# Expert weights in whole matrix rows: a ring of exactly one matrix, and gate and up in 3.7 MB transfers

## What was changed

**The walk.** An expert's hidden columns are no longer cut into four steps of gate, up and down. Gate is done whole, k by k: for each of the 8 slices of the contraction all 3584 columns, for all 3 groups. The partial sums of all of them stay in PSUM, in six banks: `row(b)` for b = 0 to 2 has columns 0 to 2047 (four times 512) of group b, for b = 3 to 5 columns 2048 to 3583 (four times 384). Then up in the same way in the same banks, each after silu has emptied it, and then down, 28 chunks in 7 units, summed up in banks 6, 7 and 0. `y_e` is written once per expert (`copy_y`), not added to three times.

**The ring.** `raw`, `w_hi` and `w_lo` now lie one behind the other, and `ring` takes their place: 8 x 3584 floats in a partition, exactly one matrix. Gate and up come in 4 transfers each, two rows of the matrix per partition, which are 28 KB contiguous, 3.7 MB in all. Down comes in 7 transfers of 4 rows per partition, 16 KB contiguous, 2.1 MB. Each load waits until the parts of the ring that it overwrites have been used; TensorE waits for a whole transfer.

**Small moves.** The maximum of the experts' token counts (`most`) is taken before the first expert's tokens are gathered. The stores of `y_sent` stand behind the first up transfer, the loads of `x_rows` behind the second.

```diff
-STEPS = 4
-WIDE = 1024
+ROUNDS = ((0, 512), (2048, 384))
 LANES = 32
 GROUPS = 3
+ROWS = len(ROUNDS) * GROUPS
 CAPACITY = GROUPS * LANES
...
-PER_EXPERT = 42
-RING = 14
+DOWN_UNIT = 4
+DOWN_CHUNKS = D_E // P
+DOWN_UNITS = DOWN_CHUNKS // DOWN_UNIT
+COUNTED = 2 * (KC - 1) + DOWN_UNITS
...
-            deep = mb("deep", [P, RING - RAW, UNIT])
+            ring = mb("ring", [P, KC * D_E])
...
-            e_silu = mb("e_silu", [P, GROUPS, 256])
-            e_hid = mb("e_hid", [P, GROUPS, 256])
-            eT = mb("eT", [P, STEPS, GROUPS, KC, LANES])
+            e_hid = mb("e_hid", [P, GROUPS * D_E // 4])
+            eT = mb("eT", [P, DOWN_CHUNKS, CAPACITY])
...
+        def row(b):
+
+            col, n = ROUNDS[b // GROUPS]
+            at = GROUPS * col // 4 + (b % GROUPS) * n
+            return col, n, at, b % GROUPS
+
+        def gate_up_unit(k):
+            return ring[:, k * D_E:(k + 1) * D_E]
+
+        def gate_up_pair(k):
+            return ring[:, (k - 1) * D_E:(k + 1) * D_E].rearrange("p (k n) -> p k n", k=2)
+
+        def down_unit(q):
+            return ring[:, q * DOWN_UNIT * D:(q + 1) * DOWN_UNIT * D]
+
+        def under(size_above, k, size):
+
+            return ((k + 1) * size - 1) // size_above
 
...
-        GATE, UP = 0, 3
-        down_at = ((6, 0), (7, 0), (5, 256))
-        down_end = (20, 32, 42)
+        down_banks = (6, 7, 0)
...
-            def load_ring(k, src, i, half):
-
-                first = isinstance(i, int) and i == 0
-                if not first or half or k >= RING:
-                    sp.wait_ge(ring_used, i * PER_EXPERT + (MOE_UNITS * half + k - RING + 1))
-                elif k < RAW:
-                    sp.wait_ge(lo_ready, MOE_U + k - RAW + 1)
+            def load_gate(k, src, i, half):
+
+                if isinstance(i, int) and i == 0 and not half:
+                    need = under(UNIT, k, D_E)
+                    sp.wait_ge(lo_ready, MOE_U - RAW + min(need + 1, RAW))
+                    if need >= RAW:
+                        sp.wait_ge(unit_used, MOE_U - SPLIT + min((need - RAW) // 2 + 1, SPLIT))
                 else:
-                    sp.wait_ge(unit_used, MOE_U - SPLIT + min((k - RAW) // 2 + 1, SPLIT))
-                sp.dma_start(ring(k).rearrange("p (a b) -> p a b", a=src.shape[1]), src).then_inc(ring_landed[k % RING], 16)
+                    sp.wait_ge(ring_used, i * COUNTED + (COUNTED * (EXPERTS * half - 1) + 2 * (KC - 1) + under(DOWN_UNIT * D, k, D_E) + 1))
+                sp.dma_start(gate_up_pair(k), src).then_inc(gate_landed[k // 2], 16)
+
+            def load_up(k, src, i, half):
+
+                if k < KC - 1:
+                    sp.wait_ge(ring_used, i * COUNTED + (COUNTED * EXPERTS * half + k + 1))
+                else:
+                    sp.wait_ge(gate_done, i * ROWS + ROWS * (EXPERTS * half + 1))
+                sp.dma_start(gate_up_pair(k), src).then_inc(up_landed[k // 2], 16)
+
+            def load_down(q, src, i, half):
+
+                k = under(D_E, q, DOWN_UNIT * D)
+                if k < KC - 1:
+                    sp.wait_ge(ring_used, i * COUNTED + (COUNTED * EXPERTS * half + KC - 1 + k + 1))
+                else:
+                    sp.wait_ge(up_done, i * ROWS + ROWS * (EXPERTS * half + 1))
+                sp.dma_start(down_unit(q).rearrange("p (m n) -> p m n", n=D), src).then_inc(down_landed[q], 16)
 
...
-                k = 0
-                for j in range(STEPS + 1):
-                    if j < STEPS - 1:
-                        for w in (eg, eu):
-                            for hf in range(4):
-                                load_ring(k, w[:, 2 * hf:2 * hf + 2, WIDE * j:WIDE * j + WIDE], i, half)
-                                k += 1
-                    elif j < STEPS:
-                        for hf in range(2):
-                            for w in (eg, eu):
-                                load_ring(k, w[:, 4 * hf:4 * hf + 4, WIDE * j:D_E], i, half)
-                                k += 1
-                    if j:
-                        chunks = KC if j < STEPS else KC // 2
-                        ed = moe_w_down[0, bass.ds(i, 1), WIDE * (j - 1):WIDE * (j - 1) + chunks * P, :].rearrange("a (p m) n -> p (a m) n", m=chunks)
-                        for hf in range(chunks // 2):
-                            load_ring(k, ed[:, 2 * hf:2 * hf + 2, :], i, half)
-                            k += 1
-                            if k == 18 and not first:
-                                store_y(i - 1, half)
...
+                for k in range(1, KC, 2):
+                    load_gate(k, eg[:, k - 1:k + 1, :], i, half)
+                for k in range(1, KC, 2):
+                    load_up(k, eu[:, k - 1:k + 1, :], i, half)
+                    if k == 1 and not first:
+                        store_y(i - 1, half)
+                    if k == 3 and not last:
...
+                q = 0
+                for col, n in ROUNDS:
+                    chunks = 4 * n // P
+                    ed = moe_w_down[0, bass.ds(i, 1), col:col + 4 * n, :].rearrange("a (p m) n -> p (a m) n", m=chunks)
+                    for part in range(chunks // DOWN_UNIT):
+                        load_down(q, ed[:, DOWN_UNIT * part:DOWN_UNIT * (part + 1), :], i, half)
+                        q += 1
 
...
+                    for b in range(ROWS):
+                        col, n, at, g = row(b)
+                        act.wait_ge(gate_done, i * ROWS + (ROWS * EXPERTS * half + b + 1))
+                        nc.scalar.activation(e_hid[:, at:at + n], psum[:, b, 0:n], ACT.Silu).then_inc(e_silu_ready, 1)
...
+                def hidden(i, b):
+                    col, n, at, g = row(b)
+                    done = ROWS * EXPERTS * half + b + 1
+                    dve.wait_ge(up_done, i * ROWS + done)
+                    V.tensor_tensor(e_hid[:, at:at + n], e_hid[:, at:at + n], psum[:, b, 0:n], ALU.mult).then_inc(e_hid_ready, 1)
+                    dve.wait_ge(e_hid_ready, i * ROWS + done)
+                    m, chunks = 4 * col // (4 * P), 4 * n // P
+                    V.transpose(eT[:, m:m + chunks, LANES * g:LANES * g + LANES],
+                                e_hid[:, at:at + n].rearrange("p (a m) -> p m a", m=chunks)).then_inc(eT_ready, 1)
+
+                def copy_y(i):
+
+                    dve.wait_ge(ring_used, i * COUNTED + COUNTED * (EXPERTS * half + 1))
+                    if not isinstance(i, int) or i:
+                        dve.wait_ge(y_stored, i * 64 + 64 * (EXPERTS - 1) * half)
+                    elif half:
+                        dve.wait_ge(scatter_done, 4 * half)
+                    V.tensor_copy(y_e[:, 2, :], psum[:, down_banks[2], 0:256])
+                    V.tensor_copy(y_e[:, 0:2, :], psum[:, 6:8, 0:256]).then_inc(y_added, 1)
 
...
+                def project(i, landed, k, order, before_row, done):
+
+                    pe.wait_ge(landed[k // 2], i * 16 + 16 * (e0 + 1))
+                    w = gate_up_unit(k)
+                    for b in order:
+                        col, n, at, g = row(b)
+                        before_row(b)
+                        for t in range(4):
+                            last = M.matmul(psum[LANES * t:LANES * t + LANES, b, 0:n], sel[:, k, LANES * g:LANES * g + LANES],
+                                            w[:, col + n * t:col + n * t + n], start=k == 0, stop=k == KC - 1)
+                        if k == KC - 1:
+                            last.then_inc(done, 1)
+                    if k < KC - 1:
+                        last.then_inc(ring_used, 1)
+
+                def gate(i):
+
+                    def before_row(b):
+                        if b == down_banks[2] and (half or not isinstance(i, int) or i):
+                            pe.wait_ge(y_added, i + e0)
+                        if b == 5 and not half and isinstance(i, int) and i == 0:
+                            pe.wait_ge(most_ready, 1)
+                    project(i, gate_landed, 0, (1, 2, 3, 4, 5, 0), before_row, gate_done)
+                    for k in range(1, KC):
+                        project(i, gate_landed, k, range(ROWS), lambda b: None, gate_done)
+
+                def up(i):
+
+                    def before_row(b):
+                        pe.wait_ge(e_silu_ready, i * ROWS + (ROWS * e0 + b + 1))
+                    project(i, up_landed, 0, range(ROWS), before_row, up_done)
+                    for k in range(1, KC):
+                        project(i, up_landed, k, range(ROWS), lambda b: None, up_done)
+
+                def down(i, units):
+
+                    for q in units:
+                        pe.wait_ge(down_landed[q], i * 16 + 16 * (e0 + 1))
+                        w = down_unit(q).rearrange("p (m n) -> p m n", n=D)
+                        for g, bank in enumerate(down_banks):
+                            for r, (col, n) in enumerate(ROUNDS):
+                                if P * DOWN_UNIT * q == col:
```

(83 more changed lines are left out.)

115 lines of the change are left out of this document (18 added, 97 removed).

## The computation

```
logits = h @ router_w;  top_val, top_idx = top_k(logits, 2);  gate = weights of the two, else 0
a = einsum('nd,edf->nef', xc, w_gate)      # w_gate: 8 x 1024 x 3584
u = einsum('nd,edf->nef', xc, w_up)        # w_up:   8 x 1024 x 3584
hid = silu(a) * u * gate
out = einsum('nef,efd->nd', hid, w_down)   # w_down: 8 x 3584 x 1024
```

## Baseline

| | before |
|---|---|
| three runs, median (lowest to highest) | 1528.81 us (1527.92 to 1530.68) |
| the profiled execution, its own time | 1526.13 us |
| its span, first to last instruction | 1523.8 us |
| mean granted TensorE clock | 0.987 |
| TensorE matmul busy, weight loads busy | 1468.8 us (96%), 1094.0 us (72%) |
| VectorE, ScalarE, GpSimd busy | 465.7, 336.7, 82.3 us |
| chain that ended last | PE 82%, DMA 12%, DVE 2% |
| DMA | 471.52 MB, mean 309 GB/s |

### Its profile

The page is one execution under the profiler, slowest core; times in us unless marked ns, Lnnn a source line. Parts: engine busy times, 40 slices in busy tenths (PEclk is TensorE's granted clock), DMA queues, the critical chain, the costliest instruction groups (busy, mean ns, idle before and its releaser), DMA issues.

```text
span 1523.8 us, 43086 instructions
## 1 busy us (share of the span) xinstructions
PE 1468.8 (96%) x20432; PEld 1094.0 (72%) x20432; DVE 465.7 (31%) x490; ACT 336.7 (22%) x376; POOL 82.3 (5%) x104
## 2 busy tenths in 40 slices
PE   7999899999999989999999999999999999999996
PEld 6999789999889988555555555557666667767754
DVE  4565754454555663102011101111101101111104
ACT  4656544343456653000000000000000000000001
POOL 2010310000101030200000000000000000000100
PEclk9999999999999999999999999999999999999999
DMA  9763366555757338899999999999999999999993
GB/s 331 240 213 134 111 211 232 179 172 166 228 171 247 119 111 315 293 407 411 382 407 410 385 398 411 385 391 410 385 393 411 380 395 410 379 397 411 412 395 140
DMA packets 163103, 471.52 MB, mean 309 GB/s; under 512 B 8477, under 2 KB 67125, under 8 KB 148592
## 3 DMA queue, kind: packets, MB, share of 16 engines
q1 hardware_dynamic: 157472, 449.44, 78.2%
q0 software_dynamic: 5456, 19.34, 3.9%
HBM read 459.99 MB, written 9.04 MB: 308 GB/s over the span
## 4 chain that ended last, share of the span: by engine, by line
PE 82%; DMA 12%; DVE 2%; POOL 1%; SPq 1%; ACT 1%; issue 1%; DVEq 0%; POOLq 0%
PE psum L1677 28%; PE psum L1725 14%; PE psum L283 10%; PE psum L285 10%; PE psum L284 10%; PE psum L1691 5%; DMA raw<-in_moe_w_up 5%; DMA deep<-in_moe_w_gate 3%; DMA deep<-in_moe_w_up 3%; POOL gates L541 1%; SPq L426 1%; DMA raw<-in_w_in 1%; PE psum L1660 1%; PE psum L1421 0%; PE psum L1470 0%
## 5 line engine op out<-in xcount | busy, mean ns | idle before, releaser
L1677 PE MATMUL psum<-deep,sel 128*32 128x256 f32 x6144 | 335.0, 379 | 3.4 <-DMA deep<-in_moe_w_gate 3.4
L1677 PEld LDWEIGHTS psum<-deep,sel 128*32 128x32 f32 x6144 | 208.1, 110 | 127.9 <-issue 3.5
L283 PE MATMUL psum<-xT_hi,w_hi 128*128 128x256 f32 (+1 forms) x800 | 227.7, 285 | 7.9 <-DVE xT_lo L903 7.9
L273 DVE TENSOR_TENSOR w_lo<-raw,w_hi 128x2048 fp32r<-128x2048 f32 (+3 forms) x88 | 197.9, 2254 | 109.3 <-ACT w_hi L266 109.3
L285 PE MATMUL psum<-xT_hi,w_lo 128*128 128x256 f32 (+1 forms) x800 | 225.3, 282 | 0.0
L284 PE MATMUL psum<-xT_lo,w_hi 128*128 128x256 f32 (+1 forms) x800 | 225.3, 282 | 0.0
L266 ACT ACTIVATE w_hi<-raw 128x2048 fp32r<-128x2048 f32 (+3 forms) x88 | 163.5, 1862 | 77.5 <-PE psum L285 66.0
L1677 PE MATMUL psum<-raw,sel 128*32 128x256 f32 x3072 | 170.3, 381 | 1.1 <-DVE sel L1173 1.1
L1725 PE MATMUL psum<-raw,eT 128*32 128x256 f32 x3072 | 169.0, 379 | 0.2 <-DMA raw<-in_moe_w_down 0.2
L1229 DVE TENSOR_TENSOR e_hid<-e_silu,psum 128x768 f32<-128x768 f32 x24 | 22.9, 955 | 465.4 <-issue 300.8
L283 PEld LDWEIGHTS psum<-xT_hi,w_hi 128*128 128x128 f32 (+1 forms) x800 | 151.8, 190 | 9.9 <-DVE xT_lo L903 8.6
(11 more groups left out here) (286 smaller groups left out, 1230.5 us busy)
## 6 DMA issues: line engine op xcount, KB each, us to landing
deep<-in_moe_w_up SPq DMA_DIRECT2D x72, 1024.0 KB, 18.5
deep<-in_moe_w_gate SPq DMA_DIRECT2D x72, 1024.0 KB, 18.5
raw<-in_moe_w_down SPq DMA_DIRECT2D x64, 1024.0 KB, 19.3
deep<-in_moe_w_down SPq DMA_DIRECT2D x48, 1024.0 KB, 17.0
raw<-in_moe_w_gate SPq DMA_DIRECT2D x40, 1024.0 KB, 22.4
raw<-in_moe_w_up SPq DMA_DIRECT2D x40, 1024.0 KB, 19.8
raw<-in_w_in SPq DMA_DIRECT2D x36, 1024.0 KB, 6.4
raw<-in_ffn_w_gate SPq DMA_DIRECT2D x10, 1024.0 KB, 5.5
```

Source lines behind the costliest of these rows:

```text
L273: nc.vector.tensor_tensor(w_lo[0:parts, u % SPLIT, 0:n], raw[0:parts, u % RAW, 0:n], w_hi[0:parts, u % SPLIT, 0:n].bitcast(F32), ALU.subtr ...
L283: nc.tensor.matmul(o, lhs[0], rhs[0], start=start, stop=False)
L1677: last = M.matmul(psum[LANES * t:LANES * t + LANES, bank + g, 0:256], sel[:, kk, LANES * g:LANES * g + LANES], w[:, c, 256 * t:256 * t + 2 ...
```

## Expected

TensorE was taken to bound the first experts and the weight stream the later ones. From 1526.1 us, minus 24.0 of lost time and 2.9 of TensorE work, came 1499.2; plus 2.7 for the median, forecast 1502 us, range 1496 to 1516.

## Timing with the edit

The edit saved 1.6% of the run time.

| | before | after |
|---|---|---|
| median of the runs (lowest to highest) | 1528.37 us (1525.87 to 1530.68, 4 runs) | 1503.32 us (1502.01 to 1504.31, 4 runs) |
| the profiled execution, its span | 1526.13, 1523.8 us | 1504.31, 1502.3 us |
| TensorE matmul, weight loads busy | 1468.8, 1094.0 us | 1463.3, 898.4 us |
| chain that ended last | PE 82%, DMA 12% | PE 93%, DMA 2% |
| DMA packets, data | 163103, 471.52 MB | 95096, 470.89 MB |

The kernel after takes 0.9836 of the time before (95% interval 0.9818 to 0.9854), 25.1 us less by the medians. The forecast was 1502 us, with a range of 1496 to 1516.

What follows compares the result with a forecast made beforehand.

Steps and rivals of the forecast that it cites:

- What bounds the kernel: Experts: about three and a half at TensorE's pace, then four at the weight stream's; 24.0 us lost and recoverable.
- The packets: Weight stream: 16 KB packets carried on to 427 GB/s, 28 KB to 430, against 406 and 420 today.
- The 64 KB distance of down's rows: Down's loads: rival that wider-spaced partition rows lower the rate, 1546 us or near 1618; slower, chance 0.08.
- The small transfers: Weight stream: the small transfers stay and slow it for 16 us per expert, costing 2.5 us.
- the rival's account: Rival that the stream stays short: unexplained 2.8 us per expert remain, 1515 us; chance 0.17 together with a slow transpose.
- The cover: Ring: a pair's slot is wanted 27 us after it is free, filled in 9.0; say 16 us spare.
- Today's rates in the new ring: Ring: even at 109.8 us per expert the stream loses 1.4, 10 over seven, covered; cut-up pieces keep the forecast time.
- the second of my cases: Stream or transpose still cost part of the gain: 1508 to 1520 us, chance 0.17.
- TensorE's work: Gate and up matmuls: 144 fewer groups at 2.5 ns each save 0.36 us per expert, 2.9 in all.
- rows 9: Mixer matmuls: 0.11 us at 256 columns, 0.23 at 512, read as no fixed part; by them the sum is 1502.1 us.
- The added waits: Between gate, up, down and experts: silu, transposes and the `y_e` copy cost 0; upper bound 11 us over eight experts.
- What would show it: Expected signs: near-zero `ring` waits, experts of 108.4 us, DMA share visibly below 1 from 623 us, rates above 420 GB/s.

Runs made afterwards that it cites:

- The crossed runs: Kernel after with gate and up gathered in 4 KB pieces: 1520.54 us; kernel before with all gate and up units in 8 KB pieces: 1508.93 us.
- one-row kernel: Kernel after with gate and up in 8 transfers of one matrix row (14 KB pieces) instead of 4 of two: 1500.78 us, again 1500.96 us.

## Looking back

### Why the prediction was right, and where it was not

**What bounds the kernel: right.** TensorE at its own pace first, then the stream; 24.0 us lost, and 21.7 of them recovered.

**The packets: right in size.** Carried on from two rows I had 430 and 427 GB/s, measured 431 and 426. The crossed runs show what they are worth: long pieces bring 18.6 us in the old walk, and the new walk keeps 7.0 of its 25.1 us without them. The pieces were not cut up on their way either: of 3061 packets in the second expert's window 1925 are of 8 KB or more, about the 1024 + 896 pieces asked for.

**The 64 KB distance of down's rows: right** that it does nothing. With it, down moves at 426 GB/s; the rival falls, and it never came near 383.

**The small transfers: wrong in size.** I had put 2.5 us per expert on them and an unexplained 2.8 us on the rival's account. The token loads alone are 3.1 us, in 24 us rather than 16. At full rates I had the stream at 105.1 us per expert; the creep says 110.1, just above the upper bound of 109.8. Of the 5.0 us between, I can name 0.6 by the window. The bytes of the small transfers (0.79 MB, 1.8 us) belong in the sum too; I had charged only the slowdown, but in the slow window part of these bytes is already counted. What else is in the difference stays open.

**The cover: right in kind, wrong in size.** The ring did cover nearly all that the stream lost, and that is what decided. I had put it at 16 us, 27 less the filling of a pair; a lone pair took 10.8 us, which would leave 16.3. But the queue is not empty when an up pair is issued. Without most of the token loads, where nothing creeps, it takes 16.6 to 17.5 us, which leaves about 10; in the second expert of the kernel after it takes 19.0, which leaves 8.1. Five times 1.66 us is 8.3, and so the cover gave out in the seventh expert for 2.1 us, in one profile out of two.

**Today's rates in the new ring: wrong.** I had written that even at today's rates TensorE need not wait, and that the time is the forecast's if the long pieces are cut up. With 4 KB pieces for gate and up the new walk had 14.2 us of waits, from the fourth expert on, and took 1520.5 us, beyond the range. Its up transfers took 20.1 us in the second expert and 23.6 in the third, 3.5 us more per expert where I had allowed 1.4, and the late issues on SyncE were in no term. That the time came out within 2 us of the forecast, with landings 5.0 us further apart than at full rates and the cover half as large as I had it, is in part luck: with a little less speed in the stream it would have been the second of my cases.

**TensorE's work: right.** 0.36 us per expert was forecast; gate and up took 41.44 + 20.72 + 10.36 = 72.52 us before (the second expert's chain, the first of these in the earlier trace rows) and 72.16 now:

```profile
775.06 20.72 PE psum L1677 x384
...
806.14 10.36 PE psum L1691 x192
```

Of the two bounds, 0 and 2.9 us, the row of the same kind of matmul was the right one, and the fixed 2.5 ns per group of four holds at 512 and 384 columns. The reading of rows 9 as proportional was too coarse for a part of this size. Over many steps of the same timeline 256 columns take (562.74 - 560.39) / 20 = 117.5 ns and 512 take (588.18 - 577.46) / 46 = 233.0, so there too some 2 ns look fixed. For the one-row kernel with its matmuls cut back to 256 columns, and 384 to 256 and 128, there is no time, so what the wider matmuls bring is not shown by a run of its own.

**The added waits: right.** There is no wait for silu, transposes or `y_e` between experts. The groups of the kernel after, mean ns of one behind the comma:

```profile
L1235 DVE STREAM_TRANSPOSE eT<-e_hid 128x512 f32<-128x512 f32 x24 | 25.2, 1051 | 0.8
...
L1232 DVE TENSOR_TENSOR e_hid<-e_hid,psum 128x512 f32<-128x512 f32 x24 | 15.9, 661 | 542.8 <-PE psum L1658 542.8
...
L848 ACT ACTIVATE e_hid<-psum 128x512 f32<-128x512 f32 x24 | 14.3, 597 | 780.7 <-PE psum L1658 780.7
```

Forecast were 1.09, 0.64 and 0.54 us; in proportion to columns is near enough, low by up to 10% for silu.

**What would show it: wrong in one sign.** I expected a DMA share visibly below 1 from 623 us on. In the second expert it is 1.00 at 413 GB/s, since the stream never had the 3 us of air per expert that my best case gave it.

### What to carry to other kernels

Where two resources run level, find the one that loses ground by its backlog (time from issue to landing, expert by expert), not by its busy share; then list what the lagging one loses per round, because the losses do not add up in time: whichever is removed first takes the gain until the buffer covers the rest. Transfers of a ring must be small enough that filling one, alone in the queue, fits into the time in which the rest of the ring is used: with a quarter of the ring it just did, with an eighth it did with air, with a half it cost 110 us. Long contiguous pieces are worth having (406 GB/s at 4 KB, 420 at 8, 426 at 16, 431 at 28), and most of the time is had at 8 KB, 18.6 us of 25.1 here. They also keep the engine that issues them free.

### What the runs showed of the hardware that I had not expected

Four loads of 96 KB into 32 partitions each are a hundredth of an expert's bytes. Cut to a sixth of that in six experts they gave the kernel before 18.5 us. In the kernel after, while they are under way, the stream of long pieces falls from 428 to about 372 GB/s over 24 us. A transfer that is alone in the queue is slower than the queue's rate: 3.7 MB in 10.8 us and 7.3 MB in 20.7 us, about 340 and 355 GB/s, against 426 to 431 with others behind it.
